# Softmax scaling inside the turn of the probabilities, out-projection rests at another place, last weight unit in two transfers

**Profiler page.** The page is one execution under the profiler, slowest core; times in us unless marked ns, Lnnn a source line. Parts: engine busy times, 40 slices in busy tenths (PEclk is TensorE's granted clock), DMA queues, the critical chain, the costliest instruction groups (busy, mean ns, idle before and its releaser), DMA issues.

```text
span 1447.8 us, 27480 instructions
## 1 busy us (share of the span) xinstructions
PE 1383.6 (96%) x12111; PEld 829.9 (57%) x12111; DVE 549.1 (38%) x995; ACT 422.1 (29%) x760; POOL 0.2 (0%) x4
## 2 busy tenths in 40 slices
PE   6999889999999999999889999999999999999896
PEld 3788557888888888878768333333333333333331
DVE  3699884522322333377975102111121103011122
ACT  4423485522222223366583211101121111101111
POOL 0000000000000000000000000000000000000000
PEclk8999999999999999999999999999999999999999
DMA  9989903532331142331238999999999999999995
GB/s 352 384 314 331 369 1 117 175 100 75 117 99 46 58 175 88 118 116 59 109 125 341 398 369 410 409 410 410 411 410 410 413 409 410 410 412 408 409 413 228
DMA packets 134749, 391.55 MB, mean 270 GB/s; under 512 B 7104, under 2 KB 38368, under 8 KB 124384
## 3 DMA queue, kind: packets, MB, share of 16 engines
q1 hardware_dynamic: 133792, 388.85, 70.2%
q10 hardware_dynamic: 832, 0.88, 0.2%
HBM read 388.66 MB, written 1.05 MB: 269 GB/s over the span
## 4 chain that ended last, share of the span: by engine, by line
PE 80%; DMA 8%; DVE 6%; SPq 4%; ACT 1%; issue 1%; DVEq 0%; ACTq 0%
PE bank L1302 23%; PE bank L1260 8%; PE bank L1118 5%; PE bank L1117 5%; PE bank L1116 5%; DMA weight_ring<-in_exp_w 5%; PE bank L822 4%; PE bank L824 4%; PE bank L823 4%; DMA weight_ring<-in_w_ada 3%; PE bank L1125 3%; PE bank L1127 3%; PE bank L1126 3%; PE bank L1268 3%; SPq L651 3%; PE bank L766 2%
## 5 line engine op out<-in xcount | busy, mean ns | idle before, releaser
L1302 PE MATMUL bank<-weight_ring,xT 128*32 128x512 f32 (+1 forms) x3296 | 366.1, 561 | 7.0 <-issue 4.8
L1302 PEld LDWEIGHTS bank<-weight_ring,xT 128*32 128x32 f32 x3296 | 112.4, 111 | 207.4 <-issue 206.7
L2393 DVE TENSOR_TENSOR scratch<-scratch,bank 64x512 f32<-64x512 f32 (+1 forms) x60 | 38.4, 639 | 260.9 <-ACT scratch L1769 259.1
L1260 PE MATMUL bank<-weight_ring,scratch 128*32 128x512 f32 x1152 | 136.5, 593 | 0.5 <-DMA weight_ring<-in_exp_w 0.3
L1118 PE MATMUL bank<-slot_halves,slot_halves 128*128 128x512 f32 x336 | 130.7, 389 | 0.0
L1117 PE MATMUL bank<-hT_halves,slot_halves 128*128 128x512 f32 x336 | 130.7, 389 | 0.0
L1116 PE MATMUL bank<-slot_halves 128*128 128x512 f32 x320 | 124.6, 389 | 0.0
L2016 DVE SCALAR_TENSOR_TENSOR weight_ring<-scratch,conv_weights,weight_ring 128x512 f32<-128x512 f32 (+1 forms) x207 | 121.1, 635 | 2.2 <-ACT weight_ring L1560 0.3
L823 PE MATMUL bank<-hT_halves,slot_halves 128*128 128x512 f32 (+1 forms) x336 | 114.9, 342 | 0.0
L822 PE MATMUL bank<-slot_halves,slot_halves 128*128 128x512 f32 (+1 forms) x268 | 98.5, 368 | 1.0 <-DVE hT_halves L1898 1.0
L1902 DVE TENSOR_TENSOR slot_halves<-weight_ring,slot_halves 128x1024 fp32r<-128x1024 f32 x44 | 53.8, 1226 | 107.2 <-ACT slot_halves L1516 107.2
(11 more groups left out here) (325 smaller groups left out, 1816.1 us busy)
## 6 DMA issues: line engine op xcount, KB each, us to landing
weight_ring<-in_exp_w SPq DMA_DIRECT2D x183, 1024.0 KB, 18.6
weight_ring<-in_w_ada SPq DMA_DIRECT2D x24, 2048.0 KB, 14.2
weight_ring<-in_exp_w SPq DMA_DIRECT2D x58, 768.0 KB, 14.8
weight_ring<-in_ffn_w SPq DMA_DIRECT2D x33, 1024.0 KB, 5.5
hT<-in_exp_w SPq DMA_DIRECT2D x22, 1024.0 KB, 18.5
extra_unit<-in_exp_w SPq DMA_DIRECT2D x11, 1024.0 KB, 19.4
weight_ring<-in_w_out SPq DMA_DIRECT2D x4, 2048.0 KB, 11.0
weight_ring<-in_w_in SPq DMA_DIRECT2D x6, 1024.0 KB, 7.9
```

The costliest lines, as they stand in the source:

```text
L1260: i = mm(bank[6][quarter, :], at01[:, c0:c0 + BLOCK], w2[:, i_, half * 512:(half + 1) * 512], start=(first and i_ == 0), stop=(last and i_ ...
L1302: i = mm(ps[BLOCK * job:BLOCK * (job + 1), 0:cw], gathered_block(e, k, b), w[:, kk, a * cw:(a + 1) * cw], start=(k == 0), stop=(k == KT - 1))
```

**Old kernel.**

| | us |
|---|---|
| median of three runs | 1452.64 (1452.42 to 1453.12) |
| the profiled execution | 1449.56 |
| its span | 1447.8 |
| PE busy | 1383.6 (96%) |
| DVE busy | 549.1 (38%) |
| ACT busy | 422.1 (29%) |
| DMA, mean over the span | 270 GB/s |

**Computes.**

```python
def gqa(q, k, v):
    ...
    s = jnp.einsum('bqkgd,bskd->bkgqs', qg, k, preferred_element_type=jnp.float32) * (HEAD_DIM ** -0.5)
    p = jax.nn.softmax(s, axis=-1).astype(v.dtype)
    o = jnp.einsum('bkgqs,bskd->bqkgd', p, v)
...
    o_lat = jnp.concatenate([a_lat, c_lat], axis=-1) @ w_out
...
def moe_swiglu(h, w_r, b_r, w1, w3, w2):
    ...
    for e in range(N_EXPERTS):
        out = out + combine[:, e:e + 1] * swiglu(hf, w1[e], w3[e], w2[e])
```

**Modification.** The probabilities are no longer scaled on VectorE. VectorE scales the 128 x 128 identity by the inverse sums instead, and TensorE multiplies each probability tile with that diagonal, which turns and scales it in one ordinary product. The first four out-projection rests of both layers move behind the last head. The last unit of expert weights is loaded as two transfers (even and odd rows), each with a semaphore of its own.

```diff
+        inverse_sums = [scr[:, o + 1792 + i * P:o + 1792 + (i + 1) * P] for i in range(4)]
...
+                        if g == NG - 1 and u == ROW_UNITS[j] - 1:
+                            even_odd = rows_[f0:f0 + 256, :].rearrange("(p q) n -> p q n", q=2)
+                            load(v, unit_row(v)[:, 0:D], even_odd[:, 0, :])
+                            sp.dma_start(unit_row(v)[:, D:2 * D], even_odd[:, 1, :]).then_inc(c_in, 16)
+                            continue
                         load(v, unit_row(v), rows_[f0:f0 + 256, :].rearrange("(p q) n -> p (q n)", q=2))
...
                             for kt in range(nk):
-                                i = pe.transpose(bank[4 + hh][:, kt * P:(kt + 1) * P],
-                                                 prob[2 * (p % 2) + hh][:, kt * P:(kt + 1) * P], ident)
+                                i = mm(bank[4 + hh][:, kt * P:(kt + 1) * P],
+                                       prob[2 * (p % 2) + hh][:, kt * P:(kt + 1) * P],
+                                       inverse_sums[2 * (p % 2) + hh], start=True, stop=True)
                             i.then_inc(m["pt_mm"], 1)
...
                 for i_ in range(2):
+                    if g == NG - 1 and u == ROW_UNITS[j] - 1 and i_ == 1:
+                        pe.wait_ge(c_in, 32 + 16 * (r + 1))
...
-                    if l == 1 and st == 4:
-                        mixer_rest(1, IN_TILES)
...
-                    if l == 1 and 3 <= st < 6:
-                        mixer_rest(1, IN_TILES + st - 2)
...
-                    if l == 0 and st in (8, 9, 10, 11):
-                        mixer_rest(0, IN_TILES + st - 8)
...
                     if st:
-                        n = TT - U[st - 1][2] * P
                         for hh in range(2):
                             u = 2 * (st - 1) + hh
                             dve.wait_ge(m["exp_done"], u + 1)
                             link(dve.reciprocal(att[:, 96 + u:97 + u], att[:, 64 + u:65 + u]))
-                            pr = prob[2 * ((st - 1) % 2) + hh][:, 0:n]
-                            ts(pr, pr, att[:, 96 + u:97 + u], None, ALU.mult).then_inc(m["prob_ready"], 1)
+                            if u >= 4:
+                                dve.wait_ge(m["pt_mm"], u - 3)
+                            ts(inverse_sums[u % 4], ident, att[:, 96 + u:97 + u], None,
+                               ALU.mult).then_inc(m["prob_ready"], 1)
+                for j in range(3):
+                    mixer_rest(l, IN_TILES + j)
                 dve.wait_ge(m["root"], 3)
                 dve.reciprocal(rstd[0:TQ // 4, 0:P], rstd[0:TQ // 4, 0:P]).then_inc(norm_inv, 1)
                 x_rest(l, KT + 2)
                 x_rest(l, KT + 3)
+                mixer_rest(l, IN_TILES + 3)
```

**Predicted.** No single engine was taken to bound the kernel by much where the change acts, with TensorE setting the pace after it. The terms 3 + 2 + 0.4 - 0.8 = 4.6 us gave 1457.2 us, range 1449.5 to 1462.5.

**Effect.** Slower: a run takes 1.0% more time than it did.

The kernel after took 1467.42 us (median of four runs, 1465.74 to 1473.13) against 1452.88 us before: 1.0102 times, 95% interval 1.0083 to 1.0121, so about 14.5 us slower (the ratios here and below come from all the runs and differ a little from the quotients of the medians). The prediction was 1457.2 us with a range of 1449.5 to 1462.5; the time lies above the range.

What follows compares the result with a forecast made beforehand.

Steps and rivals of the forecast that it cites:

- a product takes two passes: Turns before the products with V: eight float32 products recorded as sixteen instructions; eight more passes, some 0.94 us per four-tile pair.
- some 0.4 us of it would fall into an old wait of TensorE: Four-tile pair of the first layer: part of the extra turn time falls into TensorE's wait for scaled probabilities.
- a four-tile step of about 3.7 us: First layer: the time TensorE alone needs for a four-tile pair with the dearer turns, against 3.20 us before.
- where 0.5 was taken: First layer: estimated loss of +0.5 us in each of eight four-tile pairs.
- The two-tile pairs of layer 0: First layer: two-tile pairs gain half the extra passes of a four-tile pair, yet save about 1 us among them.
- where 3 were forecast: First layer in all: +0.5 us in each of eight four-tile pairs, less about 1 us among two-tile pairs, so +3 us.
- In layer 1 the sum was +2: Second layer: four leaving rests give back some 4 us, eight dearer turns cost about 6, so +2 us.
- the rests behind the last head cost little: Behind the last head: VectorE idles 3.16 and 4.10 us before the reciprocal, three rests take about 3.6; +0.4 us.
- the last unit in halves: Last expert unit: about half of its 1.92 us of products run before the last bytes land, -0.8 us.
- The delays did pass on to the end: Both layers' delays pass on, since the expert stream starts only when the second layer's buffers come free.

**Why the prediction missed.**

The main cause of the loss is the second pass (a pass is one recorded TensorE instruction). Turning and scaling in one ordinary float32 product takes two TensorE instructions where a transpose takes one, and in the four-tile steps of layer 0 TensorE already ran back to back. With only that instruction put back to a transpose, every wait of the changed kernel kept and the scaling left out of the result, the kernel took 1447.93 us; as changed it takes 1467.42 us. The other parts of the change gain together: with transposes and scaled probabilities as in the original, but the rests moved and the last unit split, the kernel took 0.9976 times the original (0.996 to 0.9992).

The prediction's steps, one by one:

- That a product takes two passes was right: the counts go from x8 to x16, and eight turns from 1.02 to 1.98 us, so +0.96 us where 0.94 was estimated. The Trainium skill, in "FP8 and Floating Point Precision", section "TensorE Precision Notes", says that true float32 goes four times through the array. With the 55.6 ns for 128 columns at 2.4 GHz of the Trainium skill's page "TensorE: Matmul & The Clock Gate" (section "Wait — 56ns, not 53.3ns?") that is an estimate of 0.22 us for a product; the trace has 0.25 (1.98 / 8) in two records, about a tenth more.
- That some 0.4 us of it would fall into an old wait of TensorE, for a four-tile step of about 3.7 us, is the step that failed. The step measured 4.06 us. Before the change it was 3.10 us from start to start with no idle time on TensorE (1.06 + 1.02 + 1.02), and in the next step there was only 0.1 us more. A wait for VectorE stands there in the row of the weight loads alone, 0.76 us beside products that are still running, and the changed kernel has the same 0.76 us. Nothing was there to absorb the pass: the prediction left TensorE about 2.8 us of work of its own in a step (3.7 less 0.94) where the starts add up to 3.10. From the turns of the second four-tile pair of layer 0 to those of the first two-tile pair the loss was 6.1 us over seven pairs (28.90 against 22.84), 0.87 each, where 0.5 was taken.
- The two-tile pairs of layer 0 were to gain about 1 us and lost 0.75 (24.17 us against 23.42, from their first turns to the first product behind the last head). Here TensorE had waited, and most of the 0.49 us by which each turn grew fell into such waits. In all, layer 0 lost 6.8 us from the second pair's turns on (53.07 against 46.26), where 3 were forecast.
- In layer 1 the sum was +2: dearer turns of 6, less 4 from the four rests that leave. The turns were well sized: 31.84 us for the stage against 25.25 with transposes and all else kept. The rests were not. With transposes they gave 2.2 us there (27.86 to 25.70), about what TensorE had waited for VectorE before its turns (2.58 us, of which 0.38 stays); beside the dearer turns, 0.5 us (32.36 with the rests back among the heads, 31.84 without). A VectorE that is relieved buys no more than the waits that end with it, which the prediction had said of layer 0 and not held to in layer 1. The stage lost 4.0 us.
- That the rests behind the last head cost little was right. The reciprocal of layer 1 still waited 3.28 us for ScalarE's root, where it had waited 4.10.
- With the last unit in halves, VectorE went on 1.13 us after the last bytes were used first, where it had been 1.99: 0.86 us, as forecast (0.8). No run had the split alone, so whether all of it reaches the end is not shown.
- The delays did pass on to the end, and there was more. Of the 18.7 us between the two profiled executions, 6.8 lie in layer 0 and 4.0 in layer 1 as told above, 1.6 ahead of the second pair's turns, 1.8 between the last head of layer 0 and the first turn of layer 1, and 4.5 from the last head of layer 1 to the end (699.2 against 694.7), in spite of the gain at the last unit. The 1.8 are mainly a stop of TensorE of 1.73 us without a recorded releaser in the modulation products behind layer 0; with the rests put back it was 1.11 us, and there was none in the three profiles with transposes. Of the 4.5, 2.6 go with two stretches at the lower clock, described below. The rest lies in the expert stream, where DMA works at about 410 GB/s: from its second batch of weights behind the last head to the first use of the last bytes it took between 642.4 and 645.1 us in the five profiles, and 645.1 in that of the changed kernel, 643.1 with the rests put back. Why TensorE stopped and the clock fell was not tried.

So the sign was right, and the second pass was seen; its overlap was not, and the size was off by three times: 4.6 us forecast, 14.5 measured. The term that was mis-sized most is what a four-tile step of layer 0 pays for its second passes: 0.96 us where the step had no idle time, 0.87 on average, where 0.5 was taken.

**What to carry to other kernels.**

Whether an engine has room is read from the distances between starts: if they add up to the step, and the lines carry no idle time, what is added there is paid in full, as the 0.96 us were here, whatever the waits of the weight loads or of a neighbour suggest. Where an engine does wait, relieving its neighbour buys no more than that wait: 2.2 us of 2.58 in layer 1 here, where 4 were taken. Before work is merged into "one instruction", its cost on the engine that takes it over belongs in the sum: a float32 transpose and a float32 product of the same shape look alike in the source and cost 1 to 2 here. And parts of a change should be timed apart: here small gains (4.5 us together) were hidden under one large loss.

**What the runs showed of the hardware.**

In both profiles with the ordinary products the granted clock of TensorE fell to its lower level (1.2 GHz of 2.4) for a time early in the second out-projection. In the changed kernel TensorE had worked without a recorded break from 741.3 to 768.5 us, then waited 1.54 us for VectorE's reciprocal and went on, and then its products came 0.21 us apart in place of 0.12 (771.5 to 774.7 us). The same wait stands in the original (1.65 us) and no fall follows it. The window view of the changed kernel (window, its length, busy time and count of PE, PEld, DVE, ACT, POOL, then the granted clock, DMA share, GB/s):

```profile
770.00:772.00 2.00, 1.96 (x13) 1.87 (x14) 2.00 (x5) 0.93 (x1) 0.00 (x0) 0.86 0.84 313
772.00:774.00 2.00, 2.00 (x11) 2.00 (x11) 1.39 (x4) 1.93 (x5) 0.00 (x0) 0.50 0.46 182
774.00:776.00 2.00, 2.00 (x16) 2.00 (x15) 0.95 (x3) 1.94 (x5) 0.00 (x0) 0.79 0.00 0
```

The same stretch of the original, in the same view:

```profile
756.00:758.00 2.00, 2.00 (x16) 1.88 (x17) 1.74 (x6) 1.69 (x3) 0.00 (x0) 1.00 0.92 360
758.00:760.00 2.00, 2.00 (x19) 2.00 (x18) 0.88 (x3) 1.94 (x6) 0.00 (x0) 1.00 0.34 133
```

The clock column gives 0.86, 0.50 and 0.79 in three windows of 2 us: (0.14 + 0.50 + 0.21) x 2 is about 1.7 us of full clock lost there. With the rests back among the heads the clock was 0.50 at the same place; in the three profiles with transposes it stayed at 1.00 there.

A second fall of this kind follows some 30 us later in the changed kernel (0.54 and 0.61 from 802 to 806 us) and with the rests back (0.67 and 0.50 from 804 to 808 us). It also stands in the kernel that forms the diagonals but turns by transposes (0.73 and 0.50 from 786 to 790 us), so a fall does not need the ordinary products. The falls go with lost time. From SyncE's first weight transfer behind the last head of layer 1 to the start of its second batch it is 37.73 us in the original (754.28 to 792.01) and as much with transposes and scaled probabilities, both without a fall; 38.91 us with one fall; 40.32 us in the changed kernel (768.54 to 808.86) and 40.31 with the rests back, both with two. Why the clock fell is open.

The second surprise is VectorE: scaling a 128 x 128 diagonal took 286 ns in place of 486 ns for 128 x 512 probabilities, and no time that shows came of it: with transposes, the kernels with the one and with the other took 1447.93 and 1448.38 us.
